# Rotary key and forget gates as plain fp32 products on two column halves, with first squares written into their accumulators

### Which function is being tuned?

```python
h = rmsnorm(x, norm_mix_g[l])
proj = jnp.einsum('bsd,dn->bsn', h, w_in[l])
(c_q, c_kv, k_r, q_b, k_b, v_b, f_logit, conv_in, gate_logit) = jnp.split(proj, IN_SPLITS, axis=-1)
q_a = rmsnorm(c_q, q_norm_g[l]) @ w_uq[l]          # norm of 384 columns
kv = rmsnorm(c_kv, kv_norm_g[l]) @ w_ukv[l]        # norm of 256 columns
k_rope = apply_rope(k_r, cos, sin)                 # 32 columns: x1*cos - x2*sin, x2*cos + x1*sin
log_f = jax.nn.log_sigmoid(f_logit + b_forget[l])  # 8 columns
cum = jnp.cumsum(log_f, axis=1)
...
u = conv_in[..., :512] * jax.nn.sigmoid(conv_in[..., 512:])
u = causal_depthwise_conv(u, dw_kernel[l], dw_bias[l])
u = jax.nn.silu(layernorm(u, conv_ln_g[l], conv_ln_b[l]))
```

### What does the change do?

- The misc chunks are no longer split. VectorE multiplies the raw fp32 weights by the norm's gain into `misc_w`, which lies in the place of `w_lo`, and TensorE multiplies them as plain fp32 by `x_t`, the raw input. That is eight products of 40 columns; the blocks alternate between partitions 0 to 39 and 64 to 103 of one bank.
- ScalarE copies the second half out of the bank (`misc_b`), VectorE adds the first half and then multiplies by `rstd_x`.
- The exchanged halves are no longer computed as columns: VectorE multiplies the key by the negated sine and exchanges halves by a shuffle.
- Of three norms (query latent, key latent, layer norm of the convolution) ScalarE writes the first square into the accumulator itself; the clearing and the first addition go. The key latent has an accumulator of its own, `kv_acc`.
- In layer 0 VectorE copies the layer's parameters one chunk sooner.

```diff
-MISC = 2 * ROPE + HEADS
+MISC = ROPE + HEADS
...
-    + [(0, "misc", 1, 2)] * 2
+    + [(4 * MISC, None, 1, 2)] * 2
...
+    w_lo_off = free[0]
     w_lo = [sb(f"w_lo{i}", [P, 1024], F32R) for i in range(SPLIT)]
+    misc_w = [at(f"misc_w{i}", w_lo_off + 4 * KB * i, [P, 4 * MISC]) for i in range(SPLIT)]
...
+    misc_b = at("misc_b", r0 + 88 * KB, [P, T])
+    kv_acc = at("kv_acc", c_off, [P, T])
...
+            def first_square():
+                pool.wait_ge(sq_ready, sq.add())
+                pool.sem_inc(sq_added, 1)
+                pool.wait_ge(sq_added, sq.value)
...
-                pool.wait_ge(stat_done, stat.add())
-                passed(pool)
-                clear(lat_acc)
-                for j in range(3):
-                    add_square(lat_acc, lat_sq, j)
-                pool.wait_ge(stat_done, stat.add())
-                passed(pool)
-                clear(lat_acc)
-                for j in range(2):
-                    add_square(lat_acc, lat_sq, j + 1)
-                stat.add()
-                pool.wait_ge(evac_done, evac.add(6))
+                pool.wait_ge(stat_done, stat.add())
+                passed(pool)
+                first_square()
+                for j in range(1, 3):
+                    add_square(lat_acc, lat_sq, j)
+                first_square()
+                add_square(kv_acc, lat_sq, 4)
+                stat.add(2)
+                evac.add(6)
+                pool.wait_ge(misc_ready, l + 1)
...
-                pool.wait_ge(pv_done, pv.add(HEADS))
-                passed(pool)
-                clear(ln_acc)
-                for j in range(CT):
+                pv.add(HEADS)
+                first_square()
+                for j in range(1, CT):
                     add_square(ln_acc, ln_sq, j)
...
-                    if (l, c) != (0, 1):
+                    if c in (4, 5):
+                        rr[(c + 2) % RAW].add(32)
+                        ev.add()
+                    elif (l, c) != (0, 1):
                         split(LAT + c + 2)
...
-                        nc.scalar.activation(lat_sq[j % 2][:], c_raw[:, j, :], ACT.Square).then_inc(sq_ready, 1)
+                        nc.scalar.activation({0: lat_acc, 3: kv_acc}.get(j, lat_sq[j % 2])[:], c_raw[:, j, :], ACT.Square).then_inc(sq_ready, 1)
...
                     if c == 7:
+                        nc.scalar.copy(misc_b[0:MISC, :], s_bank[(LAST * l + 5) % BANKS][64:64 + MISC, :]).then_inc(misc_half, 1)
                         root(kv_std, KV_LORA, 0)
...
-                            nc.scalar.activation(ln_sq[k % 2][:], c_acc[:, k, :], ACT.Square).then_inc(sq_ready, 1)
+                            nc.scalar.activation((ln_sq[k % 2] if k else ln_acc)[:], c_acc[:, k, :], ACT.Square).then_inc(sq_ready, 1)
...
+            def misc_weights(l, part):
+                i = LAT + 6 + part
+                dve.wait_ge(raw_ready[i % RAW], l * RING_COUNTS[i % RAW] + MISC_AT[part])
+                of = raw[i % RAW][:, 0:4 * MISC].rearrange("p (k c) -> p k c", k=4)
+                to = misc_w[i % SPLIT][:].rearrange("p (k c) -> p k c", k=4)
+                by = params[:, l * DT + 4 * part:l * DT + 4 * part + 4].unsqueeze(2).broadcast_to([P, 4, MISC])
+                nc.vector.tensor_tensor(to, of, by, ALU.mult).then_inc(lo_done, 1)
...
                     elif c == 7:
                         b = tile_ready()
-                        evacuated(nc.vector.tensor_tensor(misc_t[0:MISC, :], s_bank[b][0:MISC, :], rstd_x[0:MISC, :], ALU.mult))
+                        split(LAT + c + 2)
+                        dve.wait_ge(misc_half, l + 1)
+                        evacuated(nc.vector.tensor_tensor(misc_t[0:MISC, :], s_bank[b][0:MISC, :], misc_b[0:MISC, :], ALU.add))
+                        evacuated_here()
+                        nc.vector.tensor_tensor(misc_t[0:MISC, :], misc_t[0:MISC, :], rstd_x[0:MISC, :], ALU.mult).then_inc(misc_ready, 1)
                     else:
                         mm.add()
-                    if c > 0 and (l, c) != (0, 1):
+                    if c in (4, 5):
+                        misc_weights(l, c - 4)
+                    elif 0 < c < 7 and (l, c) != (0, 1):
                         split(LAT + c + 2)
                     if l == 0 and 1 <= c <= 6:
                         next(tables)
-                    if (l, c) == (0, 5):
+                    if (l, c) == (0, 4):
...
                         layer_params(l)
...
                     if c == 2:
+                        dve.wait_ge(misc_ready, l + 1)
+                        mine_later(nc.vector.scalar_tensor_tensor(key_b[0:ROPE, :], misc_t[0:ROPE, :], -1.0, sin_t[0:ROPE, :],
+                                                                  ALU.mult, ALU.mult))
                         nc.vector.tensor_tensor(key_a[0:ROPE, :], misc_t[0:ROPE, :], cos_t[0:ROPE, :], ALU.mult)
-                        mine_later(nc.vector.tensor_tensor(key_b[0:ROPE, :], misc_t[ROPE:2 * ROPE, :], sin_t[ROPE:2 * ROPE, :], ALU.mult))
+                        mine_now()
+                        mine_later(nc.vector.stream_shuffle(key_b[0:ROPE, :], key_b[0:ROPE, :], HALVES))
...
+            def misc_chunk(i, part):
+                pe.wait_ge(lo_done, lo.add())
+                if part == 0:
+                    pe.wait_ge(x_ready, len(X_COPIES))
+                    pe.wait_ge(x_early, X_EARLY)
+                    pe.wait_ge(evac_done, ev.add())
+                    nt[0] += 1
+                for k in range(4):
+                    j = 4 * part + k
+                    half = 64 * (j % 2)
+                    ins = nc.tensor.matmul(s_bank[(nt[0] - 1) % BANKS][half:half + MISC, :],
+                                           misc_w[i % SPLIT][:, k * MISC:(k + 1) * MISC], x_t[:, j, :],
+                                           start=j < 2, stop=j >= 6, skip_group_check=True)
+                ins.then_inc(mm_done, 1)
...
                 statistic(lat_acc, 3)
-                chunk(LAT + 6, h, k_tiles=4, cols=MISC, rows=MISC, last=False)
-                chunk(LAT + 7, h, k_tiles=4, k0=4, cols=MISC, rows=MISC, first=False)
-                statistic(lat_acc, 2)
+                misc_chunk(LAT + 6, 0)
+                misc_chunk(LAT + 7, 1)
+                statistic(kv_acc, 2)
```

More of the change, by code:

```diff
@@ L118 @@
 CHUNK_LIST = (
-    [(1024, None, 1, 1)] * 2 + [(512, None, 1, 1)] * 2 + [(1024, None, 1, 1)] * 2 + [(0, "misc", 1, 2)] * 2
+    [(1024, None, 1, 1)] * 2 + [(512, None, 1, 1)] * 2 + [(1024, None, 1, 1)] * 2 + [(4 * MISC, None, 1, 2)] * 2
     + [(1024, None, 1, 1)] * 8
@@ L136 @@
 HALVES = [(i + ROPE // 2) % ROPE for i in range(ROPE)]
+MISC_AT = [16 * sum(c[3] for c in CHUNK_LIST[i % RAW:i + 1:RAW]) for i in (6, 7)]
 LAT, CONVS, UP, QKV, MERGE, MERGE2, OUT, FF, DOWN = 0, 8, 16, 24, 36, 68, 84, 92, 136
@@ L143 @@
 X_EARLY = 2
-OWN = 1 + 4 + 2 + STEPS + DT + 1 + FT
+OWN = 1 + 1 + 4 + 2 + STEPS + DT + 1 + FT
 TWO_PI = 2 * np.pi
@@ L153, in split_views @@
 def split_views(kind, size, to, of):
[L155 to L160, removed]
     return [(to[:, 0:size], of[:, 0:size])]
@@ L360, in trunk @@
         kr_ready = sem("kr_ready")
+        misc_half = sem("misc_half")
+        misc_ready = sem("misc_ready")
         kr_put = sem("kr_put")
@@ L441, in keys @@
                 sp.dma_start(k_t[NOPE:NOPE + 1, 2 * pair:2 * pair + 2, :],
-                             f_sum[2 * ROPE + 2 * pair:2 * ROPE + 2 * pair + 2, :]).then_inc(cum_put[pair], 16)
+                             f_sum[ROPE + 2 * pair:ROPE + 2 * pair + 2, :]).then_inc(cum_put[pair], 16)
             w_in, w_out, w_gate, w_up, w_down = (dram[k] for k in ("w_in", "w_out", "w_ffn_gate", "w_ffn_up", "w_ffn_down"))
@@ L470, in _ @@
                     with nc.allow_non_contiguous_dma("16 biases"):
-                        sp.dma_start(b_f[2 * ROPE:MISC, :], dram["b_forget"].rearrange("l h -> h l")).then_inc(in_bf, 16)
+                        sp.dma_start(b_f[ROPE:MISC, :], dram["b_forget"].rearrange("l h -> h l")).then_inc(in_bf, 16)
                 block_of(w_in, row, DT, C_KV)
@@ L476, in _ @@
                         rows = w_in[bass.ds(row + half * 4 * P, 4 * P), :]
-                        view = lambda r, a, b: r[:, 0:4 * (ROPE + HEADS)].rearrange("p (k c) -> p k c", k=4)[:, :, a:b]
+                        view = lambda r, a, b: r[:, 0:4 * MISC].rearrange("p (k c) -> p k c", k=4)[:, :, a:b]
                         load((lambda r: view(r, 0, ROPE), rows[:, C_KR:C_KR + ROPE].rearrange("(k p) c -> p k c", p=P)),
-                             (lambda r: view(r, ROPE, ROPE + HEADS), rows[:, C_F:C_F + HEADS].rearrange("(k p) c -> p k c", p=P)))
+                             (lambda r: view(r, ROPE, MISC), rows[:, C_F:C_F + HEADS].rearrange("(k p) c -> p k c", p=P)))
                 with repeat(sp, 2, [(freed, 4)]) as i:
@@ L568, in _ @@
             nc.gpsimd.memset(u_pad[:, :, 0:TAPS - 1], 0.0).then_inc(zero_ok, 1)
-            for l in layers([(sq, SQUARES), (zero, 5), (stat, 6), (score, STEPS), (pv, HEADS),
```

(27 more changed lines are left out.)

### What did one profiled run look like?

One profiled execution on the slowest core, in us unless ns is written; L12 is line 12 of the kernel. 1 busy time (PEld: TensorE's weight loads), 2 busy tenths in 40 slices (PEclk: granted clock), 3 DMA queues, 4 the chain that ended last, 5 costly groups with the idle time before them and its releaser, 6 DMA issues.

```text
span 1735.2 us, 21957 instructions
## 1 busy us (share of the span) xinstructions
PE 1719.0 (99%) x7794; PEld 1372.5 (79%) x7794; DVE 1089.5 (63%) x1644; ACT 685.7 (40%) x1130; POOL 198.6 (11%) x136
## 2 busy tenths in 40 slices
PE   9999999999999999999999999999999999999997
PEld 7777777878888888888878777778788888888886
DVE  6998887966545555543359988877755555555222
ACT  5655544343343322222235554542533433333222
POOL 1720101010020000001134210000101100000010
PEclk9999999999999999999999999999999999999999
DMA  6342120333333333333333312113334333333331
GB/s 164 80 107 62 49 61 25 104 96 97 104 97 97 97 97 97 94 91 100 83 98 70 104 49 62 44 43 109 92 93 119 89 96 95 97 96 94 99 89 70
DMA packets 309940, 152.19 MB, mean 88 GB/s; under 512 B 30372, under 2 KB 309150, under 8 KB 309868
## 3 DMA queue, kind: packets, MB, share of 16 engines
q1 hardware_dynamic: 309560, 150.99, 31.3%
q10 hardware_dynamic: 308, 0.25, 0.1%
HBM read 149.09 MB, written 2.10 MB: 87 GB/s over the span
## 4 chain that ended last, share of the span: by engine, by line
PE 93%; DVE 4%; ACT 1%; POOL 1%; issue 1%; DMA 1%; SPq 0%; ACTq 0%; DVEq 0%; POOLq 0%
PE bank L1430 71%; PE bank L1509 12%; PE bank L1490 4%; PE bank L1542 2%; PE bank L1521 2%; DVE w_lo L995 1%; POOL ln_acc L549 1%; PE bank L1466 1%; DMA raw<-in_w_in 1%; ACT w_hi L661 0%; PE bank L1453 0%; DVE c_acc L1322 0%; DVE tmp L1016 0%; PE bank L1492 0%; DVE c_acc L1325 0%
## 5 line engine op out<-in xcount | busy, mean ns | idle before, releaser
L661 ACT CAST w_hi<-raw 128x1024 fp32r<-128x1024 f32 (+4 forms) x330 | 301.3, 916 | 747.6 <-PE bank L1430 743.6
L995 DVE TENSOR_TENSOR w_lo<-raw,w_hi 128x1024 fp32r<-128x1024 f32 (+4 forms) x330 | 354.5, 1077 | 217.6 <-ACT w_hi L661 216.3
L1430 PE MATMUL bank<-h_hi,w_hi 128*128 128x512 f32 (+1 forms) x1200 | 473.6, 395 | 2.2 <-DVE w_lo L995 1.8
L1430 PE MATMUL bank<-h_hi,w_lo 128*128 128x512 f32 (+1 forms) x1200 | 467.5, 390 | 0.0
L1430 PE MATMUL bank<-h_lo,w_hi 128*128 128x512 f32 (+1 forms) x1200 | 467.3, 389 | 0.0
L1430 PEld LDWEIGHTS bank<-h_hi,w_hi 128*128 128x128 f32 (+1 forms) x1200 | 224.5, 187 | 58.7 <-issue 7.3
L1430 PEld LDWEIGHTS bank<-h_lo,w_hi 128*128 128x128 f32 (+1 forms) x1200 | 224.6, 187 | 48.9 <-issue 2.7
L1430 PEld LDWEIGHTS bank<-h_hi,w_lo 128*128 128x128 f32 (+1 forms) x1200 | 224.5, 187 | 48.1
L1016 DVE TENSOR_TENSOR tmp<-bank,rstd_x 128x512 f32<-128x512 f32 x140 | 96.7, 691 | 264.0 <-PE bank L1430 256.2
L1055 DVE SCALAR_TENSOR_TENSOR c_acc<-u_pad,dwk_l,c_acc 128x512 f32<-128x512 f32 x240 | 182.5, 783 | 0.9
L549 POOL TENSOR_TENSOR x_acc<-x_acc,x_sq 128x512 f32<-128x512 f32 x31 | 53.5, 1727 | 865.9 <-ACT x_sq L671 533.8
(11 more groups left out here) (229 smaller groups left out, 2137.7 us busy)
## 6 DMA issues: line engine op xcount, KB each, us to landing
raw<-in_w_in SPq DMA_DIRECT2D x96, 512.0 KB, 3.8
raw<-in_w_ffn_gate SPq DMA_DIRECT2D x44, 512.0 KB, 3.8
raw<-in_w_ffn_up SPq DMA_DIRECT2D x44, 512.0 KB, 3.8
raw<-in_w_ffn_down SPq DMA_DIRECT2D x32, 512.0 KB, 3.8
raw<-in_w_out SPq DMA_DIRECT2D x16, 512.0 KB, 3.8
raw<-in_w_ffn_down SPq DMA_DIRECT2D x16, 384.0 KB, 3.3
raw<-in_w_bo_a SPq DMA_DIRECT2D x16, 256.0 KB, 2.8
raw<-in_w_bo_b SPq DMA_DIRECT2D x16, 256.0 KB, 2.6
```

Of the source, the lines that this page charges most:

```text
L661: last = nc.scalar.copy(to, of)
L995: last = nc.vector.tensor_tensor(to, of, part.bitcast(F32), ALU.subtract)
L1430: ins = nc.tensor.matmul(bank_t[0:rows, :], wt[slot][:, w], x, start=first and k == 0 and p == 0, stop=last and k == k_tiles - 1 and p == 2)
```

### How long did it take before?

| | |
|---|---|
| time, median of 3 runs | 1737.06 us (1737.05 to 1737.29) |
| time of the profiled execution | 1737.0 us |
| its span | 1735.2 us |
| TensorE matmuls busy | 1719.0 us, 99% |
| TensorE weight loads | 1372.5 us, 79% |
| VectorE | 1089.5 us, 63% |
| ScalarE | 685.7 us, 40% |
| GpSimd | 198.6 us, 11% |
| mean granted TensorE clock | 0.998 |
| 58 to 98 us (convolution stage, layer 0) | TensorE busy 39.97, VectorE 37.88 of 40 us |
| a 128x1024 cast on ScalarE, subtraction on VectorE (same stage) | 1.05 us, 1.24 us |

### Faster or slower?

About level: a run takes 0.39% less time than it did.

| | before | after |
|---|---|---|
| time, median | 1737.05 us (6 runs, 1736.93 to 1737.30) | 1730.19 us (6 runs, 1730.13 to 1730.49) |
| ratio | | 0.9961, 95% interval 0.9951 to 0.9972 |
| span of the profiled execution | 1735.2 us | 1728.4 us |
| TensorE matmuls busy | 1719.0 us | 1713.8 us |
| mean granted TensorE clock | 0.998 | 0.998 |

A forecast was written before the change was run, and what follows sets the result against it. TensorE was taken to bound the kernel where the change acts. Misc products -3.7, convolution norm waits -1.4 and new waits +0.3 summed to -4.8 us, giving 1732.3 us, range 1730.2 to 1735.0.

The forecast's parts named there:

- The misc products: Latent stage, both layers: eight plain fp32 products on alternating column halves take 3.7 us instead of 5.55, saving 3.7 us in all.
- The convolution norm: Layer norm of the convolution: without GpSimd's first addition, TensorE's 0.7 us wait in each layer goes, saving 1.4 us.
- New waits: Allowance of 0.3 us taken back from the gain, for VectorE's added work in a stage where it is busy.
- VectorE's extra add and shuffle: About 1.4 us a layer more on VectorE, in a stage where it is busy 37.9 of 40 us.
- the shorter time for the first low half behind misc: Next chunk's cast and subtraction, 1.05 + 1.24 us, just fit in 1.85 us of second misc chunk plus 0.85 of statistic.
- The strongest rival: Misc products: halves don't overlap, 6.8 us instead of 5.55, VectorE waits 2 us a layer, 1742 us; slower given 0.06.

### Why was the prediction right in direction, and 2 us short in size?

Forecast were 1732.3 us and a gain of 4.8 us; measured were 1730.19 us, at the lower edge of the range given (1730.2), and 6.9 us. The gain has three parts, and the largest, 3.8 us, is that neighbouring products on the two column halves of TensorE run at once. The others are a stretched VectorE instruction that TensorE waited for (1.5 us) and the shorter chain to the convolution's norm (1.1 us); the remaining tenths lie ahead of the first convolution chunk and in differences of up to 0.1 us elsewhere. One term was sized well, two were off by some tenths, and one was missing.

**The misc products (forecast 3.7 us, measured 3.8): right.** The forecast said that eight plain fp32 products, alternating between two column halves, would take as long as four, 3.7 us, because the value products of attention in the same form did 2,560 columns in 2.30 us. The trace after has them in 3.63 us, and the statistics around them 4.52 and 4.51 us apart instead of 6.40 and 6.41. With all eight on one half those stood 7.95 us apart in both layers and the kernel took 1737.24 us, against 1737.05 us for the kernel before beside it. So the two halves at once are worth 6.9 us, and without them the misc products cost 3.1 us more than before, which is all that the rest of the change gains. From 7.06 to 3.63 us the eight products are faster by a factor of 1.94. The Trainium skill, "TensorE: Matmul & The Clock Gate", section "Measured speedup vs the span model", reports 2.38 times for three column tiles of 32; this case agrees in kind, with its 1.94 for two halves.

With the misc part undone and the rest kept, the kernel took 1733.97 us, 3.1 us under the kernel before (1737.05 us beside it). That leaves 3.8 us for misc, as the distances say.

**The missing term (measured 1.5 us): the first addition had slowed VectorE.** The forecast priced the three first squares only by the wait that a statistic had for them. The query latent's statistic had no such wait, so its first square was priced at nothing. But the addition that went had run on GpSimd beside VectorE, and TensorE was waiting there for what VectorE makes. Before, the scaling of the angles in layer 0 took 1.43 us beside the addition and a 128x512 low half in layer 1 took 1.45 us; after, 0.49 and 0.69. The waits of 0.8 and 0.6 us that TensorE had for low halves there went with them, and the stretches shrank by 0.81 and 0.70 us. Putting that norm back alone lengthened these stretches by 0.85 and 0.71 us (1732.54 us, with the kernel before at 1737.52 beside it). Adding to the changed kernel one GpSimd addition whose result nobody reads lengthened them by 0.66 and 0.49 us (1731.86 us, beside the same 1737.52), with the angle scaling at 1.28 us and the low half at 1.23. So it is contention between the two engines. The Trainium skill, "SBUF — State Buffer", section "Who interferes with whom", says that a VectorE instruction with two SBUF inputs contends with a GpSimd instruction that reads SBUF, and that `tensor_scalar` can as well, in a mode that uses both ports. The trace agrees for both forms: the low half has two SBUF inputs, the angle scaling is a `tensor_scalar`; in which mode that ran, no run here shows. All of this stood in the trace before: a wait of 0.8 us for a low half, and in layer 1 a low half of 1.45 us where others of its size took 0.69.

**The convolution norm (forecast 1.4 us, measured 1.1): right mechanism, a little too large.** The forecast took both waits of 0.7 us away whole. 0.16 and 0.18 us remained. Putting the clearing and the first addition back made the wait 0.71 us again in each layer (1731.77 us, with the kernel before at 1737.52 beside it). The chain of the changed kernel shows what stays:

```profile
360.11 0.64 ACT ln_sq L897
360.89 1.53 POOL ln_acc L556
362.49 2.16 POOL ln_acc L556
364.69 1.13 PE bank L1496 x2
```

The last two additions, 1.53 and 2.16 us, stand behind the third square, and that one comes by ScalarE at 360.11 us. Behind the first addition of 1.3 us GpSimd now waits 0.91 us for it. The third square in turn comes behind a weight cast on ScalarE; the first two lines are of the kernel before, the last two of the changed one:

```profile
362.18 1.05 ACT L661 CAST w_hi<-raw 128x1024 fp32r<-128x1024 f32 x1 [0.61 <-PE bank L1430]
363.14 0.63 ACT L889 ACTIVATE ln_sq<-c_acc 128x512 f32<-128x512 f32 x1
...
359.15 1.06 ACT L665 CAST w_hi<-raw 128x1024 fp32r<-128x1024 f32 x1 [0.61 <-PE bank L1457]
360.11 1.15 ACT L897 ACTIVATE ln_sq<-c_acc 128x512 f32<-128x512 f32 x2
```

The square starts 0.96 us after the start of the cast in both kernels, and 4.42 us before TensorE is ready for the statistic (368.27 - 0.71 - 363.14 before, 364.69 - 0.16 - 360.11 after). So removing 1.75 us at the head of the chain gave only 0.55 us a layer: what the next arrival left. That the cast sets this arrival is read from the rows and was not tried; in the changed kernel the first addition ends at 359.98 us, so close to the square that it could hold it as well.

**New waits (forecast 0.3 us against, measured none).** The forecast feared VectorE's extra add and shuffle, 1.4 us a layer, in a stage where it is 95% busy, and the shorter time for the first low half behind misc. The stretch from the key latent's statistic to the convolution norm's shows no such cost: with that norm put back it took 319.53 us in layer 0 and 319.45 in layer 1, against 319.71 and 319.40 in the kernel before. The low half of the first convolution chunk is done at 46.63 us and its first product starts at 46.69, so it was tighter than forecast: 0.06 us, where the forecast's own figures leave 0.4. The 0.18 us that layer 0 gained there go by the trace to the parameter copies: before, they filled VectorE until 48.33 us ahead of that low half, and TensorE started 1.07 us after the statistic instead of 0.88. With the misc part undone and the copies still sooner the stretch took 318.89 us, against 318.88 in the changed kernel, so lighter misc work is not the reason. The earlier copies were not tried alone.

**The way to a slower kernel.** The strongest rival, halves that don't overlap, was given 6.8 us for the products, 4 us of new waits and 1742 us. The run on one half made it real: 7.06 us for the products, no new waits, 1737.24 us. Of the 5.1 us that this rival added, the products' 2.5 were about right (3.1 measured), the 4 us of waits were not.

### What carries over to other kernels?

In this kernel plain fp32 with narrow outputs paid against three split products where neighbours sat on different column halves, and only there: check that consecutive products alternate, since on one half it costs more than it replaces. Before pricing an instruction on GpSimd by who waits for it, look at what VectorE does beside it: compare each VectorE duration with that of its equals, and if one is stretched and TensorE waits for its result soon after, the GpSimd instruction is probably on the path. In a chain fed by several arrivals, the gain of dropping the first link ends where the next arrival takes over.

### What did the runs show of the hardware that was not expected?

- An order without alternation lost only half: eight products took 5.38 us, against 3.63 alternating and 7.06 on one half. The four products of one half were issued ahead of the four of the other, and still, by the weight loads, four of the sixteen recorded halves ran beside another around the change.
- One more GpSimd addition of 1.04 us beside VectorE cost a 128x512 subtraction 0.54 us and a scaling 0.79 us. The two ended 0.55 and 0.28 us after it, less than they take alone (0.69 and 0.49), as if most of their work had stood until it was done. GpSimd's additions into the three accumulators spread from 1.27 to 2.16 us.
- Plain fp32 took 0.43 us for each of its two recorded halves, with 40 columns of weights (the loads of the run on one half) or with 128 (a statistic, 0.85 us for both), so a narrow weight makes one product no cheaper by itself. Passing from a statistic to the narrow products and back took 0.24 us more than the products' own time, whether they ran alternating or on one half.
